# Attention steps of a 1-core fp32 transformer kernel: filler matmuls around the transposes, value products after them

## The diff under test

In a step that has fillers, half of them run ahead of the first transpose and the others between the two transposes, and the value products come after the second transpose. In a step with one filler, the half ahead is empty, so the filler stands between the transposes. Steps without fillers keep their order. TensorE counts the entry that does nothing in step 4 of the odd layer as a filler. ScalarE's copies follow TensorE's order; `rich` tells it in which further steps TensorE has fillers of which ScalarE has no part.

```diff
 # TensorE, attend
-                    for step in between.get(2 * m, []) + between.get(2 * m + 1, []):
+                    steps = between.get(2 * m, []) + between.get(2 * m + 1, [])
+                    first = len(steps) // 2 if 1 <= m <= len(pairs) else len(steps)
+                    for step in steps[:first]:
                         step()
                     if 1 <= m <= len(pairs):
                         transposes(pairs[m - 1][0])
-                    if m >= 2:
+                    for step in steps[first:]:
+                        step()
+                    if m >= 2 and not steps:
                         values(pairs[m - 2])
                     if 1 <= m <= len(pairs):
                         transposes(pairs[m - 1][1])
+                    if m >= 2 and steps:
+                        values(pairs[m - 2])
 ...
 # ScalarE, attend
-            def attend(heads, between):
+            def attend(heads, between, rich):
 ...
-                    for step in between.get(2 * m, []) + between.get(2 * m + 1, []):
-                        step()
-                    if 1 <= m <= len(pairs):
-                        transposed(pairs[m - 1][0])
-                    if m >= 2:
+                    steps = between.get(2 * m, []) + between.get(2 * m + 1, [])
+                    first = len(steps) // 2 if 1 <= m <= len(pairs) else len(steps)
+                    filled = bool(steps) or m in rich
+
+                    def value_out():
+
                         a = pairs[m - 2][1]
                         at = (a.n // 2 % 2) * T
                         act.wait_ge(s_pv, a.n + 1)
                         act.activation(a.out, banks[:, 6, at:at + T], ACT.Copy).then_inc(s_o, 1)
+
+                    for step in steps[:first]:
+                        step()
+                    if 1 <= m <= len(pairs):
+                        transposed(pairs[m - 1][0])
+                    for step in steps[first:]:
+                        step()
+                    if m >= 2 and not filled:
+                        value_out()
                     if 1 <= m <= len(pairs):
                         transposed(pairs[m - 1][1])
+                    if m >= 2 and filled:
+                        value_out()
 ...
-            attend(first_heads, {i: [lambda g=g: take_gate(g) ...] for i in range(8)})
+            attend(first_heads, {i: [lambda g=g: take_gate(g) ...] for i in range(8)}, range(4, 6))
-            attend(even_heads, between)
+            attend(even_heads, between, range(5, 10))
-            attend(odd_heads, {2 * (c - 4): [...] for c in range(4, 8)})
+            attend(odd_heads, {2 * (c - 4): [...] for c in range(4, 8)}, range(4, 10))
```

More of the change, by code:

```diff
@@ L1582, in take_gate @@
                 take(U[g], (ga if g[0] == "ga" else gp)[:, g[1], :], 0, T, func=ACT.Tanh, scale=0.5)
-            attend(first_heads, {i: [lambda g=g: take_gate(g) for g in gates[2 * i:2 * i + 2]] for i in range(8)})
+            attend(first_heads, {i: [lambda g=g: take_gate(g) for g in gates[2 * i:2 * i + 2]] for i in range(8)}, range(4, 6))
             norm(1)
@@ L1626, in _ @@
                 take(U["dq", c], dqT[:, c, :], 0, T)
-            attend(odd_heads, {2 * (c - 4): [lambda c=c: take(U["dq", c], dqT[:, c, :], 0, T)] for c in range(4, 8)})
+            attend(odd_heads, {2 * (c - 4): [lambda c=c: take(U["dq", c], dqT[:, c, :], 0, T)] for c in range(4, 8)}, range(4, 10))
             squares(5)
```

## What the kernel has to compute

```python
s = jnp.einsum('bqhd,bkhd->bhqk', q, k) * D ** -0.5   # + bias or mask of the head's kind
p = jax.nn.softmax(s, axis=-1)
o = jnp.einsum('bhqk,bkhd->bqhd', p.astype(v.dtype), v)
```

## Baseline

| what | value |
|---|---|
| median of 3 runs | 1285.29 us (1284.16 to 1285.32) |
| span of the profiled execution | 1285.1 us |
| TensorE (PE) busy | 1249.4 us, 97% |
| VectorE (DVE) busy | 677.7 us, 53% |
| ScalarE (ACT) busy | 270.3 us, 21% |
| PE's share of the chain that ended last | 92% |
| granted TensorE clock | 9 tenths or more in 39 of 40 slices |

### Its profile

How to read it: one execution, slowest core, us unless ns; L and a number is a source line. 1 busy time by engine, 2 the same in 40 slices (tenths; PEclk the granted TensorE clock), 3 DMA queues, 4 the chain that set the end, 5 groups by cost and what they waited for, 6 DMA issues and landing times.

```text
span 1285.1 us, 26767 instructions
## 1 busy us (share of the span) xinstructions
PE 1249.4 (97%) x10708; PEld 945.0 (74%) x10708; DVE 677.7 (53%) x1696; ACT 270.3 (21%) x713; POOL 75.2 (6%) x134
## 2 busy tenths in 40 slices
PE   6999999999999999999999999989999999999997
PEld 4768888999999768789999997767754455445444
DVE  5355564888888536556677677794541011101104
ACT  4332304121121513630000013145300000000001
POOL 0100000000000000000000000100010000000020
PEclk9999999999999999999999999989999999999999
DMA  9999884577777683136767784893599999999990
GB/s 356 413 399 404 305 297 131 206 255 276 278 261 247 235 291 99 47 120 243 286 255 271 278 301 180 324 322 120 191 396 405 417 410 407 408 423 409 408 371 34
DMA packets 74181, 368.77 MB, mean 287 GB/s; under 512 B 8355, under 2 KB 8611, under 8 KB 49338
## 3 DMA queue, kind: packets, MB, share of 16 engines
q1 hardware_dynamic: 56594, 271.21, 56.3%
q0 software_dynamic: 17520, 96.64, 20.0%
HBM read 347.75 MB, written 20.06 MB: 286 GB/s over the span
## 4 chain that ended last, share of the span: by engine, by line
PE 92%; DVE 3%; ACT 2%; DMA 1%; SPq 1%; issue 0%; DVEq 0%
PE banks L954 20%; PE banks L692 17%; PE banks L1280 13%; PE banks L941 11%; PE banks L1329 9%; PE banks L1304 5%; PE banks L717 4%; PE banks L811 2%; PE banks L771 2%; PE banks L1021 2%; DMA ring<-stream 1%; PE banks L870 1%; PE banks L854 1%; PE banks L881 1%; DVE arena L1793 1%; PE banks L730 1%
## 5 line engine op out<-in xcount | busy, mean ns | idle before, releaser
L1721 DVE CUSTOM_DVE_ANT_0 side<-side 128x1024 f32<-128x1024 f32 x128 | 151.0, 1219 | 31.5 <-DMA side<-ada 31.4
L1280 PE MATMUL banks<-ring,arena 128*32 128x512 f32 x1536 | 166.3, 592 | 0.7 <-DVE arena L2204 0.7
L941 PE MATMUL banks<-arena,ring 128*128 128x256 f32 x704 | 160.2, 380 | 0.0
L692 PE MATMUL banks<-h,ring 128*128 128x256 f32 x640 | 144.1, 385 | 0.5 <-ACT arena L1379 0.5
L941 PEld LDWEIGHTS banks<-arena,ring 128*128 128x128 f32 x704 | 130.2, 190 | 17.2 <-issue 1.4
L692 PEld LDWEIGHTS banks<-h,ring 128*128 128x128 f32 x640 | 122.2, 192 | 20.8 <-issue 3.2
L1280 PEld LDWEIGHTS banks<-ring,arena 128*32 128x32 f32 x1536 | 50.0, 110 | 112.0 <-issue 110.9
L2307 DVE TENSOR_TENSOR arena<-arena,banks 128x256 f32<-128x256 f32 (+1 forms) x48 | 15.2, 330 | 178.9 <-ACT arena L1656 178.8
L692 PE MATMUL banks<-arena,ring 128*128 128x256 f32 x384 | 85.7, 385 | 0.5 <-ACT arena L1470 0.5
L954 PEld LDWEIGHTS banks<-h,ring 128*128 128x128 f32 x672 | 81.5, 192 | 2.1
L954 PE MATMUL banks<-arena 128*128 128x128 f32 x672 | 81.9, 275 | 0.0
(11 more groups left out here) (335 smaller groups left out, 1558.5 us busy)
## 6 DMA issues: line engine op xcount, KB each, us to landing
ring<-stream SPq DMA_DIRECT2D x247, 512.0 KB, 5.5
ring<-experts SPq DMA_DIRECT2D x96, 1024.0 KB, 14.7
side<-ada POOLq DMA_DIRECT2D x64, 1024.0 KB, 7.6
side<-experts SPq DMA_DIRECT2D x24, 1024.0 KB, 14.8
arena<-experts SPq DMA_DIRECT2D x8, 1024.0 KB, 14.8
yrows<-side POOLq DMA_DIRECT2D x1, 6144.0 KB, 39.9
hrows<-side POOLq DMA_DIRECT2D x1, 5632.0 KB, 23.4
arena<-lasts SPq DMA_DIRECT2D x8, 512.0 KB, 14.7
```

The source lines that it names most:

```text
L692: last = pe.matmul(bank(u, a, a + T), ring[:, s, (k0 + kc) * P:(k0 + kc + 1) * P], moving[:, kc, :], start=(kc == 0), stop=(kc == kn - 1))
L941: last = pe.matmul(banks[:, 4 + c // 2, (c % 2) * T:(c % 2 + 1) * T], ring[:, s, c * P:(c + 1) * P], hid[:, j % 2, :], start=False, stop=F ...
L1280: ins = pe.matmul(banks[BLOCK * j:BLOCK * (j + 1), t, :], hg[:, k, BLOCK * t:BLOCK * (t + 1)], ring[:, m, (j % 2) * 512:(j % 2 + 1) * 512] ...
L1721: dve.tensor_tensor_reduce(weights, weights, cond[:, 0 if layer0 else 1, :], 1.0, 0.0, ALU.mult, ALU.add, accum_out=msum[:, n:n + 1]).then ...
```

## Forecast, written ahead of the run

TensorE was taken to bound the attention steps; even layer +5 us, odd layer +8.4 us and a 0.7 us gain in the first attention summed to +12.7 us. Forecast 1297.5 us, range 1289.5 to 1302.

## On the chip

New time over old: 1.0139, so slower.

The changed kernel takes 1303.91 us (median of 4 runs, 1300.42 to 1305.87); the kernel before takes 1285.30 us beside it (4 runs, 1284.16 to 1286.71). The ratio is 1.0139, with a 95% interval of 1.0120 to 1.0158: 18.6 us slower. The profiled execution took 1303.36 us and has a span of 1301.8 us, 16.7 us more than the span before.

The account below looks back on a forecast made before the run.

Parts of the forecast that it names:

- its own sum: Whole kernel: even layer 5 us and odd layer 8.4 us slower, first attention gaining 0.7 us, together +12.7 us.
- the odd layer's term: Odd attention 8.4 us slower: about 1.3 in each of steps 3 to 6, 2.3 in step 7, 1.3 up to step 2.
- Copy waits removed: Step 1 of each attention: second transpose no longer waits 0.67 us for the first's copy, 2.0 us in all.
- The first attention gains 0.7 us: First attention: two projections stand ahead of its first transposes, so it only gains 0.7 us.
- VectorE's time from the end of the value products to ready probabilities: Softmax chain behind the value products three pairs back: 2.44 us in the even layer, about 2.05 us in the odd.
- Even layer 5 us slower: Even attention: steps 5, 6, 7 grow about 1.6, 1.7, 2.3 us; 0.5 added in step 2, 0.4 and 0.7 back.
- The stages behind the odd attention give nothing back: Feed-forward and experts behind the attentions: bound by TensorE, so they give back none of the loss.
- The strongest way to the other side: Attentions: VectorE's wait hides under the scores, giving about 1282 us; faster by over 0.2% had chance 0.08.

## Review

### Why the prediction was wrong

The direction, the mechanism and the place were right; the size was not. An increase of 12.2 us was forecast (its own sum gave 12.7) and 18.6 us measured, and 1303.91 us lies above the range that ended at 1302.

The main cause of the measured outcome: TensorE's transposes need probabilities from VectorE. Before, the filler matmuls (projections that the layer needs anyway) ran while VectorE worked on them; the change puts the first transposes of a step right behind the scores, so that the fillers now come behind TensorE's wait. VectorE can't be earlier, because the ring that keeps the probabilities of six heads lets it begin a pair's softmax only when the value products of three pairs back are done, and it begins that pair before it finishes the one that TensorE transposes next. TensorE's waits for probabilities grew from 3.2 to 18.7 us. With the changed order kept as it is and eight heads kept in place of six in the two later attentions, the kernel took 1288.13 us, so 15.8 of the 18.6 us hang on the ring; with eight heads the two orders differ by 2.7 us. The value products at the end of the step lengthen the waits a little: with them left between the transposes, and the fillers alone moved, the waits were 16.0 us and the time 1303.42 us. No run changed the order of VectorE's own work, so what that would give back with six heads is open.

The Trainium skill, page "Perfetto Trace Analysis", section "Optimization Strategy", says that the same gap repeating on the engine that should be saturated can mean too little SBUF for the next tile. The trace agrees: gaps of 1.13 to 2.50 us repeated in steps 5 to 7 of the two later attentions, and two more places for heads took them away, or left 0.9 us at most.

Below, "clock lost" is the time for which the granted TensorE clock fell short of full speed: over a profile's stretches of ten microseconds, ten times what is missing to 1.00. A step's growth is taken from the end of the value products of one step to those of the next.

The step that failed is the odd layer's term, 8.4 us forecast and 12.3 measured, in two parts. Up to step 2 it allowed 1.3 us and 4.3 us came: VectorE comes to this attention later than was taken, so that TensorE waited 3.53 us in step 1 where about 2.0 us was allowed (1.3 with the copy wait of 0.7 taken off). And it put nothing down for TensorE's clock: the fillers of steps 1 and 7 ran partly at half speed and took 5.31 and 3.56 us, where the same work at full clock takes 3.62 and 1.89. The clock is the larger part, about 3 of the 3.9 us (1.7 in each of the two fillers, less 0.4 by which step 0 was faster than before); the wait is 1.5 us too small, and steps 3 to 6 came out 0.6 us under their sum.

Point by point:

- Copy waits removed (in step 1 of each attention the second transposes wait 0.67 us until ScalarE has copied the first out of their PSUM bank; 2.0 us in all). These three went. One of 0.67 us appeared in step 4 of the odd layer, where the filler does nothing but the code takes the order of a filled step.
- The first attention gains 0.7 us: it gained 0.53 us, but this was lost again before 210 us, so nothing of it is left in the time.
- VectorE's time from the end of the value products to ready probabilities, 2.44 us in the even layer. Right to the hundredth: 2.44 us in the changed kernel too.
- Even layer 5 us slower: it was 4.3 us (both kernels begin it at 478.83). Steps 5, 6 and 7 grew by 1.5, 1.5 and 2.05 us, against 1.6, 1.7 and 2.3.
- Odd layer 8.4 us slower: it was 12.3 us. Steps 3 to 6 grew by 1.1, 1.2, 0.9 and 1.4 us, against 1.3 each, the stretch up to step 2 by 4.3 and not 1.3, and step 7 by 3.7 and not 2.3.
- What was mis-sized up to step 2. No value products stand before it; VectorE comes late to this attention, since the top-k mask and the rotary embedding of the queries are ahead of the first softmax in its queue, and it is busy 9.55 of the 10 us from 840 us on. The trace before shows it (all engines, odd layer, step 1):

```profile
846.74 1.76 DVE L1793 SCALAR_TENSOR_TENSOR arena<-arena,sin 32x256 f32<-32x256 f32 x4
...
848.09 3.72 PE L692 MATMUL banks<-h,ring 128*128 128x256 f32 x16
...
850.70 0.55 DVE L1774 TENSOR_SCALAR logit<-logit,stats 128x128 f32<-128x128 f32 x2
...
851.65 0.49 PE L870 MATMUL banks<-constants,logit 128*128 128x128 f32 x3
```

The first head's probabilities were ready at 851.25, and the transposes behind the 3.7 us projection (848.09) began at 851.65, so the projection had covered nearly all of VectorE's delay. I read only TensorE's row there, which shows no wait, and took the delay from the even layer. Putting that one filler back ahead of its transposes did not help (1301.28 us, not clear of the changed kernel's runs): the wait moved to step 2 (2.33 us), whose transposes stand right behind the scores too. So it is VectorE's late start in the odd layer against early transposes in all of its first steps.

- What was left out: TensorE's clock. The sum held idle time only. The changed kernel's profile lost 8.5 us of full clock against 5.1 before. Span less clock lost went from 1280.0 to 1293.3 us, 13.3 us, against the 12.7 of the sum; the other 3.4 us of the 16.7 between the two profiles are clock. That the sum of the idle time comes so near is in part luck: its wait in odd step 1 was too small, its even layer, its steps 3 to 6 of the odd one and its gain in the first attention too large. That the longer waits brought the low clock is shown as far as this: with eight heads kept, the waits for probabilities in steps 3 to 7 went but for 0.59 and 0.51 us, the slow step 7 went too, and clock lost fell to 3.4 us; 5.1 of the 15.5 us between those two profiles are clock. A share of it is chance: executions of the one kernel before had mean granted clocks of 0.995 to 0.998, and the changed kernel's run of 1300.42 us had 0.995, its three others 0.993. The 18.6 us between the medians hold 1.9 us more than the 16.7 between the two profiles.
- The stages behind the odd attention give nothing back. Right: 396.8 us before and 396.9 us after, from its end to the end of the span.
- The strongest way to the other side, that VectorE is ahead often enough: in steps 3 to 7 of the even layer TensorE waited for it each time, 0.97 to 2.50 us.

Neither half of the change was good by itself. The fillers moved alone took 1303.42 us; the value products moved alone took 1300.54 us, for another reason: nothing is left between the two transposes, and 18 waits of 0.67 us for the copy out of the one PSUM bank stand open. Together they cost 18.6 us and not their sum of about 32, since the fillers between the transposes cover the copies that the moved value products uncovered.

What stays open: how the 2.7 us that the changed order costs with eight heads divide (it waits 3.6 us in odd step 1 where the other order waits for nothing there but a copy, and longer in odd step 4; it saves three copy waits of 0.67 us, and its profile lost 1.7 us more of full clock), and about 3 us of the slowdown with the value products moved alone.

### What to carry to other kernels

A matmul between two dependent ones covers the chain that is running at that moment; before it is moved to cover a short wait (0.67 us), find the longer chain (2.44 us) that it covers where it stands, and look for it in the other engine's row, since TensorE's row shows no wait where the cover is complete. What a deeper ring is worth depends on the order of the work around it: here two more places for heads were worth 15.8 us in the one order and nothing that could be measured in the other. Add to a sum of new waits on a busy TensorE some time for its clock, here 3.4 of 16.7 us.

### What the runs showed of the hardware

The granted clock stood at 1.00 in most stretches, and what a profile lost of full clock, apart from its last stretches, was 1.7 us for the kernel before with eight heads kept, 5.1 us for the kernel before, 8.5 us for the changed one and 10.2 us for the changed one with odd step 1 put back. After a wait of 3.34 us in the kernel before, the stretch from 840 to 845 us had a clock of 0.50 (1.2 GHz) and sixteen matmuls of 256 columns took 5.90 us, against 3.62 to 3.72 us at full clock. In the changed kernel it also fell where single waits were short, in step 7 of the odd layer, behind waits of 1.74, 1.55 and 2.06 us in three steps one after another: the step's eight matmuls took 3.56 us in place of 1.89. From 885 to 890 us, just before, TensorE had been busy 3.45 of 5 us at a clock of 1.00. The timed runs of the changed kernel spread over 5.5 us, those of the kernel before over 2.6 us.

The Trainium skill, page "TensorE: Matmul & The Clock Gate", section "What's actually happening", says that the clock has only the two levels of 1.2 and 2.4 GHz. The rows agree: values between, such as 0.83 over ten microseconds, come with matmuls at half speed for a part of the stretch.
